# Gathered expert rows handled in groups of two instead of four

### What is the reference?

```python
def peer(h, w_q, sub_keys, u_tab, v_tab):
    ...
    best_s, best_c = lax.top_k(cand.reshape(t, PEER_HEADS, PEER_TOPK * PEER_TOPK), PEER_TOPK)
    ...
    experts = i1 * PEER_N_KEYS + i2
    gates = jax.nn.softmax(best_s, axis=-1).astype(h.dtype)
    def block(inp):
        xb, eb, gb = inp
        act = jax.nn.gelu(jnp.einsum('td,thkd->thk', xb, u_tab[eb]), approximate=False)
        return jnp.einsum('thk,thkd->td', gb * act, v_tab[eb])
```

### Which lines change?

A group has two picks, so there are 64 groups in a unit. Of the picks that TensorE took out of four, the first pair gets the larger half and the second pair the rest: 3 become 2 and 1, 4 become 2 and 2, 2 become 1 and 1. The pieces of the other work are run after every second group, so they stand behind the same picks as before. `gelus`, `pick_w` and `diag` still have two buffers, now of two picks each; `rows` still has nine slots. `ALL` is only a number above every stage.

```diff
-GROUP = 4
+GROUP = 2
 GROUPS = PICKS // GROUP
 ROWS = 9
-ALL = 2 * GROUPS
+ALL = 2 * PICKS
...
-TE_PICKS = [te_picks_of(u, g) for u in range(UNITS) for g in range(GROUPS)]
+TE_PICKS = [te_picks_of(u, g // 2) // 2 if g % 2 else -(-te_picks_of(u, g // 2) // 2)
+            for u in range(UNITS) for g in range(GROUPS)]
...
         for g in range(GROUPS):
             group_of_picks(u, g)
-            rest.run(g)
-            after.run(g)
+            if g % 2:
+                rest.run(g // 2)
+                after.run(g // 2)
```

### What does the profiler show before the change?

How to read it: one execution, slowest core, us unless ns; L and a number is a source line. 1 busy time by engine, 2 the same in 40 slices (tenths; PEclk the granted TensorE clock), 3 DMA queues, 4 the chain that set the end, 5 groups by cost and what they waited for, 6 DMA issues and landing times. The chain is left out here.

```text
span 1641.0 us, 11102 instructions
## 1 busy us (share of the span) xinstructions
PE 1300.3 (79%) x3212; PEld 598.2 (36%) x3212; DVE 1089.7 (66%) x2496; ACT 334.9 (20%) x843; POOL 635.1 (39%) x529
## 2 busy tenths in 40 slices
PE   8998989577887695978798786888899676767765
PEld 3444434233343242533344242444344232223222
DVE  1117956795657695768647696777658696868665
ACT  0203221211212122131221122232222121122111
POOL 1002322243434544424343444434344454544552
PEclk9999999798898897988999897999999888989888
DMA  9975999999999999999999999999999999999995
GB/s 372 422 290 214 418 421 422 409 377 421 402 421 415 411 408 420 410 422 411 421 422 420 420 411 420 421 404 408 412 422 419 417 417 418 413 417 417 422 416 232
DMA packets 92060, 658.56 MB, mean 401 GB/s; under 512 B 10496, under 2 KB 10512, under 8 KB 13664
## 3 DMA queue, kind: packets, MB, share of 16 engines
q0 software_dynamic: 74432, 538.82, 79.8%
q1 hardware_dynamic: 17568, 119.04, 17.7%
HBM read 656.77 MB, written 1.05 MB: 401 GB/s over the span
## 5 line engine op out<-in xcount | busy, mean ns | idle before, releaser
L768 PE MATMUL moe<-rows,diag 128*128 128x512 f32 x1628 | 845.4, 676 | 314.8 <-ACT diag L999 314.5
L422 POOL DMA_INDIRECT rows<-in_peer_uv,experts x512 | 627.7, 1226 | 965.5 <-PE moe L768 557.1
L1360 DVE CUSTOM_DVE_ANT_0 rows<-rows,h 128x1024 f32<-128x1024 f32 x512 | 616.1, 1224 | 381.9 <-DMA rows<-in_peer_uv,experts 379.5
L768 PEld LDWEIGHTS moe<-rows,diag 128*128 128x128 f32 x1628 | 343.2, 217 | 792.1 <-issue 408.5
L464 PE MATMUL ring<-w_ring,work 128*128 128x512 f32 x552 | 242.9, 593 | 4.4 <-ACT work L798 2.0
L992 ACT ACTIVATE gelus<-dots 128x4 f32<-128x4 f32 x128 | 26.3, 206 | 994.5 <-DVE dots L1360 994.5
L999 ACT ACTIVATE diag<-ident,pick_w 128x128 f32<-128x128 f32 x407 | 132.9, 391 | 127.8 <-DVE pick_w L1371 127.8
L464 PEld LDWEIGHTS ring<-w_ring,work 128*128 128x128 f32 x552 | 103.8, 190 | 130.0 <-issue 127.9
L1341 DVE SCALAR_TENSOR_TENSOR x<-rows,pick_w,x 128x1024 f32<-128x1024 f32 x105 | 134.6, 1282 | 0.5
L464 PE MATMUL ring<-rows,work 128*128 128x512 f32 x200 | 90.1, 606 | 1.8 <-DVE work L1037 1.1
L464 PEld LDWEIGHTS ring<-rows,work 128*128 128x128 f32 x200 | 38.4, 195 | 48.0 <-issue 46.4
(11 more groups left out here) (129 smaller groups left out, 632.4 us busy)
## 6 DMA issues: line engine op xcount, KB each, us to landing
w_ring<-in_peer_w_q SPq DMA_DIRECT2D x25, 1024.0 KB, 9.1
w_ring<-in_hy_w_in SPq DMA_DIRECT2D x24, 1024.0 KB, 10.1
rows<-in_hy_w_in SPq DMA_DIRECT2D x16, 1024.0 KB, 26.1
w_ring<-in_hy_w_out SPq DMA_DIRECT2D x12, 1024.0 KB, 13.5
rows<-in_peer_uv,experts POOLq DMA_INDIRECT x512, 10.1
w_ring<-in_mla_w_out SPq DMA_DIRECT2D x8, 1024.0 KB, 14.3
rows<-in_peer_w_q SPq DMA_DIRECT2D x7, 1024.0 KB, 10.7
w_ring<-in_mla_w_down SPq DMA_DIRECT2D x8, 704.0 KB, 10.8
```

What stands on the lines that cost most here:

```text
L422: pool.indirect_dma_start(rows[:, slot, :], None, a["peer_uv"], bass.IndirectOffsetOnAxis(experts[:, u % 2, p:p + 1], 0)).then_inc(rows_la ...
L768: last = nc.tensor.matmul(moe[:, c * BANK:(c + 1) * BANK], diag[:, group % 2, k, :], rows[:, slot, D + c * BANK:D + (c + 1) * BANK], start ...
L1360: last = nc.vector.tensor_tensor_reduce(out=rows[:, slot, 0:D], in0=rows[:, slot, 0:D], in1=h[:], scale=1.0, scalar=0.0, op0=ALU.mult, op1 ...
```

### How fast was the old version?

| | before |
|---|---|
| device time, median of 3 (lowest to highest) | 1643.64 us (1643.04 to 1647.13) |
| the profiled execution: its own time, its span | 1642.72 us, 1641.0 us |
| bytes moved, mean rate, rate of the best slice | 658.56 MB, 401 GB/s, 422 GB/s |
| rate, slices 1 to 40 (GB/s) | 372 422 290 214 418 421 422 409 377 421 402 421 415 411 408 420 410 422 411 421 422 420 420 411 420 421 404 408 412 422 419 417 417 418 413 417 417 422 416 232 |
| busy PE, DVE, ACT, POOL | 1300.3, 1089.7, 334.9, 635.1 us |
| gelu on ScalarE (x128), one | 206 ns |
| pick weights on VectorE (x128), one | 159 ns |
| dot product on VectorE (x512), one | 1224 ns |
| adding one pick on VectorE (x105), one | 1282 ns |
| row gather, issue to landing, median | 10.1 us |

### What was predicted before the run?

The prediction took the kernel to be bound by its gathers nearly everywhere. From 1643.6 us it took 4 for the dips and 5 for the end and added 1 for extra work: about 1635.5 us, between 1627 and 1643.

### Faster or slower?

The edit hardly moved the run time (-0.49%).

| | before | after |
|---|---|---|
| device time, median of 6 (lowest to highest) | 1645.12 us (1642.07 to 1647.13) | 1635.19 us (1634.08 to 1636.88) |
| ratio to before, 95% interval | | 0.9951 (0.9936 to 0.9966) |
| the profiled execution: its own time, its span | 1642.72, 1641.0 us | 1635.36, 1633.6 us |
| busy PE, DVE, ACT, POOL | 1300.3, 1089.7, 334.9, 635.1 us | 1307.1, 1106.9, 373.7, 607.4 us |
| row gather, issue to landing, median | 10.1 us | 15.0 us |

The kernel is about half a per cent faster: 9.9 us between the medians, 7.4 us between the two profiled spans. The ratio with its interval amounts to 8.1 us of 1645, and when both kernels were measured again on another chip 7.9 us lay between their medians, so the gain is known as 8 to 10 us. ScalarE and VectorE work 39 and 17 us more.

The account below looks back on a forecast made before the run.

Parts of the forecast that it names:

- Six gathers instead of four can be under way: In the gather stream: with pairs VectorE's late pick waits for two dots, not four, allowing up to six gathers under way.
- Bound by the gathers: Nearly everywhere: 658.56 MB at the best slice's 422 GB/s make 1561 us of a 1641 us span.
- 4 us of the 24 us in dips are won: Outside the first four slices and the last: about 24 us are missing, most in dips; pairs win back 4 us.
- the dip to 408 GB/s: A stretch with VectorE over 90% busy; its DMA share of 1.00 was why only part was counted as won.
- the dip to 376 GB/s: The lowest of the gather-rate dips, which were put between 376 and 413 GB/s; shown where VectorE is over 90% busy.
- The end gets 5 us shorter: After the last dot: one pick left on TensorE instead of three and weights some 0.5 us sooner, together 5 us.
- where 0.5 was counted: At the end: weights come some 0.5 us sooner because VectorE no longer adds a row ahead of them.
- only a third of the 6.81 us: At the end: of three TensorE picks within 6.81 us after the last dot, one is left, 2.3 us.
- The added work costs 1 us: 128 more gelus and pick weights, plus uncovered gelus on VectorE, mostly absorbed by its waiting for rows: 1 us in all.
- the way to a slower kernel: Rival: 0.6 us more on VectorE for some 30 fours, 18 us against 9 gained, 1652 us; slower by over 0.3%: 0.11.

### Why was the prediction right in time, and where its steps were off?

The forecast was 1635.5 us and the measured time is 1635.19 us. The mechanism held: slots are freed earlier and the end is shorter. The closeness is partly luck. The end was put at 5 us and gave 3.7 us in the profile; the gathers less the added work were put at 3 us and gave 3.7 us. The rate of the gathers moved in another pattern than the one described. And the kernel before, from whose 1643.64 us the forecast takes 8.1, measured 1645.12 us beside the result and 1642.3 us later: a spread far above the 0.3 us between forecast and result.

**The main cause, outright.** The kernel is bound by its gathers, and a gather can only be issued when one of nine slots is free. Pairs free slots sooner, and what counts is the slot of the row which VectorE adds itself and which formerly waited behind four dot products, now behind two. Moving that addition alone from behind the fourth dot to behind the second, with groups of four kept, made the kernel 7.4 us faster (1642.32 to 1634.95 us; this includes 2.2 us at the end of its profiled span, of which 1.4 us are a higher clock of TensorE there, and the weights of TensorE's picks came some 0.8 us sooner too). Holding it back as long as before in the kernel with pairs cost 3.3 us (1637.69 against 1634.36 us; 1.5 to 4.7 us by the single runs), and the last row was then no earlier than before the change (its dot product started at 1624.48 us, against 1623.79), though TensorE used its picks in pairs. Letting GpSimd run seven rows ahead instead of nine in the kernel with pairs cost 27.7 us (1662.86 us against the 1635.19 measured apart for pairs on nine). The other half of the gain is the end, where less work is left after the last row: with only the last four picks of the kernel split into two pairs it took 1638.00 us, 4.3 us less than before.

**"Six gathers instead of four can be under way."** It holds. The median time from issue to landing went from 10.1 to 15.0 us while a row still arrives every 2.4 to 2.5 us at the end of both timelines, so about two more are queued (4.9 / 2.45). But the longer queue in itself is not the gain: with groups of four and only the addition moved ahead of two dots, the median was 11.3 us and the kernel as fast (1634.95 us), and with seven rows ahead in pairs it was 10.0 us, as in the kernel before, and the kernel 20.5 us slower than that one. GpSimd's wait for VectorE's row fell from 257.9 to 174.6 us, while its wait for TensorE's picks rose from 557.1 to 656.0 us.

**"Bound by the gathers."** It holds: from 164 to 1558 us the core moves 413 to 420 GB/s, near the 422 GB/s of its best slice, and freeing one slot earlier made it faster. The Trainium skill, page "DMA: Bandwidth & Descriptors", section "Where 436 GB/s comes from", puts the ceiling of one core's ports at 435.2 GB/s. The trace agrees with such a ceiling: no slice before or after passes 423 GB/s. The same section lets about 358 GB/s, half of a stack's 716, bind between HBM and SBUF; with one core running alone the trace disagrees, with a mean of 401 GB/s before and 403 after.

**"4 us of the 24 us in dips are won."** The sum came out, the reason and the picture did not. Only a sixth was counted as won because the DMA share in the dip to 408 GB/s was already 1.00. That share did not mean a full rate: with pairs the same 41 us ran at 419 GB/s with a share of 1.01, and the dip to 376 GB/s went to 421. In the profiles the last row's dot product starts 3.7 us earlier. But this is not a small part of every dip: up to 820 us the rate rose from 413 to 420 GB/s, 10.9 us of transfer, and after 820 us it fell from 417 to 414, 5.3 us given back. Part of the lead, by my reading and not shown alone, was only rows and weights lying ready earlier, worth nothing at the end: with pairs in the first two of the four units and fours behind, a lead of 10.9 us shrank to 0.8 us, and the kernel still ended 4.0 us earlier than before. And where no slot is freed for long, two more rows ahead do not carry over. Around the scores of the attention in layer 1 the timeline of GpSimd reads, before and then after (start, duration, operation, idle before and its releaser):

```profile
1084.02 0.94 POOL L422 DMA_INDIRECT rows<-in_peer_uv,experts  x1 [0.30 <-issue]
1095.20 0.94 POOL L422 DMA_INDIRECT rows<-in_peer_uv,experts  x1 [10.24 <-PE moe L768]
```

```profile
1077.77 0.94 POOL L424 DMA_INDIRECT rows<-in_peer_uv,experts  x1 [0.39 <-PE moe L770]
1089.52 0.94 POOL L424 DMA_INDIRECT rows<-in_peer_uv,experts  x1 [10.82 <-PE moe L770]
```

and the windows there, before and then after:

```profile
1082.00:1092.00 10.00, 10.00 (x32) 4.72 (x31) 4.49 (x11) 4.08 (x7) 2.66 (x2) 1.00 1.01 419
1092.00:1102.00 10.00, 6.36 (x16) 2.49 (x14) 8.79 (x13) 0.20 (x1) 4.38 (x3) 0.93 0.98 383
1102.00:1112.00 10.00, 9.24 (x28) 4.93 (x29) 8.07 (x17) 9.16 (x26) 4.27 (x4) 0.73 0.98 361
```

```profile
1082.00:1092.00 10.00, 10.00 (x29) 4.57 (x28) 7.84 (x16) 3.49 (x5) 1.70 (x2) 1.00 0.77 302
1092.00:1102.00 10.00, 6.10 (x14) 2.20 (x12) 8.81 (x17) 5.94 (x19) 6.75 (x6) 1.00 0.99 394
1102.00:1112.00 10.00, 8.88 (x43) 5.78 (x44) 7.24 (x13) 6.46 (x17) 3.92 (x4) 1.00 1.01 427
```

In both kernels TensorE spends 10 us on the score products of eight heads, from 1083.0 us before and from 1077.3 us after, and uses no pick meanwhile; GpSimd issues nothing for 10.2 and 10.8 us. Before, the rate still held through the piece and sagged behind it, to 361 GB/s. With pairs it falls already during GpSimd's standstill, to 302 GB/s from 1082 to 1092 us. Against 422 GB/s the three windows lose 2.4 us of transfer before and 3.4 us after: the change does not mend this piece and pays 1 us more there. Why, and why the second half lost elsewhere, stays open. The loss itself repeats: a second profile of the kernel with pairs has 419 and 414 GB/s in the two long windows. The start of the last dot product can differ by 2 us between profiles of the same work, as the kernel with only its last four split started its own 2.0 us earlier than the kernel before.

**"The end gets 5 us shorter."** The mechanism was right, the size off: 3.7 us in the profile, 4.3 us when isolated. The weights came 0.8 us sooner, where 0.5 was counted (from the start of the last dot product to the first diagonal it is 2.54 us before and 1.75 after). The step that failed is that only a third of the 6.81 us, 2.3 us, would be left on TensorE. TensorE had been idle 3.76 us before the last three picks, and these ran together as one stretch of 8.11 us. Two windows of the kernel after:

```profile
1618.00:1623.00 5.00, 4.83 (x6) 2.19 (x7) 3.42 (x6) 1.75 (x5) 0.00 (x0) 0.50 0.02 8
1623.00:1626.00 3.00, 3.00 (x7) 1.03 (x5) 0.14 (x1) 0.55 (x1) 0.00 (x0) 0.90 0.00 0
```

Up to 1623 us the granted clock is 0.50, the 1.2 GHz level, so the first pair was still in work when the last pick's diagonal was ready at 1622.25 us; VectorE could add the sum only at 1626.31 us, 4.1 us later. The Trainium skill, page "TensorE: Matmul & The Clock Gate", Part 1, gives the two states of the clock gate as 1.2 GHz when idle and 2.4 GHz when busy; the trace shows both levels, 0.50 here behind the idle time and 1.00 in the busy stretch from 1082 us. How long the end takes depends on that level: with fours it took 17.2 us in the kernel before, and 15.8 us in a kernel with pairs in the first two of the four units and fours at the end, where the same three picks took 5.42 us; with pairs it took 13.5 us, and 12.5 us in the second profile.

**"The added work costs 1 us."** It was not measured alone, so the 1 us itself stays unproven, but the argument for it shows in the timeline. Where VectorE is full, in unit 0, most pairs have a row to add that covers the gelu. VectorE's operations in such a stretch, before and then after:

```profile
325.82 1.22 DVE L1360 CUSTOM_DVE_ANT_0 rows<-rows,h 128x1024 f32<-128x1024 f32 x1
...
332.92 0.15 DVE L1371 TENSOR_TENSOR pick_w<-gelus,gates 128x4 f32<-128x4 f32 x1
```

```profile
325.19 1.22 DVE L1362 CUSTOM_DVE_ANT_0 rows<-rows,h 128x1024 f32<-128x1024 f32 x1
...
328.68 0.15 DVE L1373 TENSOR_TENSOR pick_w<-gelus,gates 128x2 f32<-128x2 f32 x1
...
332.23 0.15 DVE L1373 TENSOR_TENSOR pick_w<-gelus,gates 128x2 f32<-128x2 f32 x1
```

From the first dot product to the last pick weights it is 332.92 - 325.82 = 7.1 us for a four and 332.23 - 325.19 = 7.0 us for two pairs. Elsewhere VectorE does stand idle ahead of the weights, 64.3 us in all instead of 14.9, but it waits 57.0 us less for rows. So the way to a slower kernel, 0.6 us more for each four in all routing stretches and 1652 us in sum, did not come about.

### What carries over to other kernels?

When a ring of buffers feeds a transfer-bound kernel, ask how long the last user of each slot holds it: moving one addition ahead of two dot products was worth as much here (7.4 us) as halving the whole group (8 to 10 us), within the intervals. The median latency from issue to landing does not tell what a ring is worth: at 10 us the kernel took 1642 us with nine rows ahead in fours and 1663 us with seven in pairs. My reading is that it shows the queue of calm stretches, while the number of rows issued ahead covers a stall of the engine that frees them. And look at the end of the span by itself: a smaller last group shortens it even where the rest of the kernel does not care.

### What did the runs show of the hardware that was not expected?

Seven rows ahead instead of nine, at the same median latency of 10 us as the kernel with fours, still made the kernel with pairs 27.7 us slower: the late windows ran at 397 GB/s instead of 413 and 419. And a DMA share of 0.98 or 0.99 went with 397 GB/s, 1.00 with 408 in one stretch and with 413 and 414 in others, 1.01 with anything from 413 to 427: the share of busy time hardly shows what the rate shows. The same three picks on TensorE took 6.81 us where the granted clock began at 0.50 and 5.42 us where it was 1.00 throughout, and that alone moves the end of the kernel by 1.4 us.
